# All projections of a core's own 64 tokens read raw float32 weights with 64 stationary columns, in place of weights split in two parts

### Which function is being tuned?

```python
h = x + 0.5 * swiglu(rmsnorm(x), w1_gate, w1_up, w1_down)          # FFN 1
p = rmsnorm(h) @ w_in            # q | k | v | fourier | gate_f | gate_a
y_f = Re(FFT2(fourier part)) @ w_fourier_branch                    # over positions and 128 channels
y_a = axial rotary attention(q, k, v) @ w_attn_branch              # 16 heads on 4 key heads
h = h + (sigmoid(gate_f) * y_f + sigmoid(gate_a) * y_a) @ w_out
h = h + cross_attention(rmsnorm(h), rmsnorm(mem)) @ w_co           # 4 heads, 256 memory rows
h = h + 0.5 * swiglu(rmsnorm(h), w2_gate, w2_up, w2_down)          # FFN 2
out = rmsnorm(h)
```

### Which lines change?

Every unit is multiplied raw: `piece` is what `piece_native` was. So the 25 chunks of the units up to co are no longer split; of the chunks from 38 on only k, v, f0, f1, ck0, ck1 and cv are (`SPLIT`), all by ACT and DVE, and `low_weights` is gone. The units' stationary operands (`x_own`, `a_own`, `o_own`, `co_own`) are plain float32 with 64 columns, written in one step, and out and cq read `scaled` directly: `m_own` and the steps `o_low`, `a_low`, `merged_high`, `merged_low`, `own_low` and the cross copy in `own_norm` are gone. POOL makes `x_own` as one product of `h_own` and the gain, in place of two copies. From k on only two of the four `w_hi` buffers are used; the other two become `raw` buffers at chunk 45 and 46, and the places at which further `raw` buffers join the ring are new.

```diff
-FIRST_NATIVE = FIRST["ffn2_0"]
+OF_UNITS = {c for _, pieces, _ in UNITS for c, *_ in pieces}
+SPLIT = [c for c in range(N_CHUNKS) if c not in OF_UNITS]
...
-SLOT, BEFORE = places(RING, {FIRST["q1"]: 1, FIRST["ga1"] + 1: 1, FIRST["ya1"]: 1, FIRST["ya1"] + 1: 2,
-                             FIRST["ck0"]: 1, FIRST_NATIVE + 9: 2, FIRST_NATIVE + 11: 5}, N_CHUNKS)
+SLOT, BEFORE = places(RING, {FIRST["gf0"]: 3, FIRST["yf0"]: 1, FIRST["ck0"]: 2, FIRST["out"] + 3: 2,
+                             FIRST["cq"]: 1, FIRST["ffn2_0"] + 13: 4})
...
-POOL_LO = [FIRST["f1"], FIRST["ga0"], FIRST["ga0"] + 1, FIRST["out"] + 1, FIRST["cv"]]
...
-        x_own = at("x_own", [P, D_TILES, 2 * OWN], 0, F32R)
+        x_own = at("x_own", [P, D_TILES, OWN], 0)
...
-            nc.gpsimd.tensor_copy(x_own[:, :, 0:OWN], bits(x_hi[:, :, 0:OWN])).then_inc(S["x_own_made"], 1)
-            nc.gpsimd.tensor_copy(x_own[:, :, OWN:], bits(x_lo[:, :, 0:OWN])).then_inc(S["x_own_made"], 1)
+            tt(x_own[:, :, :], h_own[:, :, :], gain[:, G_MIX, :].unsqueeze(2).to_broadcast([P, D_TILES, OWN]),
+               ALU.mult).then_inc(S["x_own_made"], 1)
...
-            for c in POOL_LO[:3]:
-                low_weights(c)
...
-            for c in POOL_LO[3:]:
-                low_weights(c)
...
-            pe.wait_ge(*lo_ready(c))
-            out = unit_bank(u)[:, col0:col0 + width]
...
-                nc.tensor.matmul(out, stack[:, k, :], w_hi[HI_SLOT[c]][:, s], start=k == 0, stop=False)
-                last = nc.tensor.matmul(out, stack[:, k, :], w_lo[SLOT[c]][:, s], start=False,
-                                        stop=k == k_tiles - 1)
...
-                piece(U["out0"], i, [("m_lo", 1, 0), ("m_lo", 2, 4)])
+                piece(U["out0"], i, [("merged", 1, 0), ("merged", 2, 4)])
...
-            piece(U["cq"], 0, [("own_lo", 1, 0)])
+            piece(U["cq"], 0, [("own_gained", 1, 0)])
```

More of the change, by code:

```diff
@@ L121, with places @@
 LAST_CHUNK = [pieces[-1][0] for _, pieces, _ in UNITS]
-FIRST_NATIVE = FIRST["ffn2_0"]
+OF_UNITS = {c for _, pieces, _ in UNITS for c, *_ in pieces}
+SPLIT = [c for c in range(N_CHUNKS) if c not in OF_UNITS]
+NTH_SPLIT = {c: n for n, c in enumerate(SPLIT)}
 KIB = 1024
 RING = 6
-def places(count, extra, chunks):
+def places(count, extra):
     slot, before, free = [], [], [(b, None) for b in range(count)]
-    for c in range(chunks):
+    for c in range(N_CHUNKS):
         free[0:0] = [(count + i, None) for i in range(extra.get(c, 0))]
@@ L346, in lo_ready @@
         def lo_ready(c):
-            by_pool = sum(p <= c for p in POOL_LO)
-            return (S["pool_lo_made"], by_pool) if c in POOL_LO else (S["lo_made"], c + 1 - by_pool)
+            return S["lo_made"], NTH_SPLIT[c] + 1
         def chunk_cols(c):
@@ L358, in product @@
             return nc.tensor.matmul(out, a[1], b[0], start=False, stop=stop)
-        UNIT_STACK = {"q": x_own, "gf": x_own, "ga": x_own, "yf": a_own, "ya": o_own, "out": m_own, "cq": x_own,
+        UNIT_STACK = {"q": x_own, "gf": x_own, "ga": x_own, "yf": a_own, "ya": o_own, "out": scaled, "cq": scaled,
                       "co": co_own, "ffn2_": scaled, "down2_": ff_own}
@@ L726, in o_high @@
                 for e, rows in ((0, LOW), (1, HIGH)):
-                    copy(o_own[rows, 2 * g:2 * g + 2, 0:OWN], source[:, :, e, :]).then_inc(S["o_hi"], 1)
+                    copy(o_own[rows, 2 * g:2 * g + 2, :], source[:, :, e, :]).then_inc(S["o_out"], 1)
             def z_high():
@@ L795, in _ @@
             hi_through(ya1)
-            def merged_high(n):
-                act.wait_ge(S["merged"], n + 1)
-                s = slice(4 * n, 4 * n + 4)
-                copy(m_own[:, s, 0:OWN], scaled[:, s, :]).then_inc(S["m_hi"], 1)
             def own_norm(tag, half):
-                at, s = 2 * OWN_NORM[tag] + half + 1, slice(4 * half, 4 * half + 4)
+                s = slice(4 * half, 4 * half + 4)
                 act.wait_ge(*taken_at(OWN_NORM_AFTER[tag] + half))
                 nc.scalar.activation(own_sq[:, s, :], h_own[:, s, :], ACT.Square).then_inc(S["own_squared"], 1)
-                if tag == "cross":
-                    act.wait_ge(S["own_gained"], at)
-                    copy(x_own[:, s, 0:OWN], scaled[:, s, :]).then_inc(S["own_hi"], 1)
             def own_root(tag, cols):
@@ L855, in _ @@
             for e, rows in ((0, LOW), (1, HIGH)):
-                copy(co_own[rows, :, 0:OWN], source[:, :, e, :]).then_inc(S["co_hi"], 1)
+                copy(co_own[rows, :, :], source[:, :, e, :]).then_inc(S["co_out"], 1)
             unit_out(U["co0"])
@@ L1113, in pt_low @@
                       pt_hi[:, :, s]).then_inc(S["pt_lo"], 1)
-            def o_low(g):
-                dve.wait_ge(S["o_hi"], 2 * g + 2)
-                source = pv_bank.rearrange("p (d e t) -> p d e t", e=2, t=OWN)
-                for e, rows in ((0, LOW), (1, HIGH)):
-                    minus(o_own[rows, 2 * g:2 * g + 2, OWN:], source[:, :, e, :], o_own[rows, 2 * g:2 * g + 2, 0:OWN])\
-                        .then_inc(S["o_lo"], 1)
             def z_low():
@@ L1217, in own_gain @@
                    ALU.mult).then_inc(S["own_gained"], 1)
-            def own_low(tag, half):
-                s = slice(4 * half, 4 * half + 4)
-                dve.wait_ge(S["own_hi"], 2 * OWN_NORM[tag] + half + 1)
-                minus(x_own[:, s, OWN:], scaled[:, s, :], x_own[:, s, 0:OWN]).then_inc(S["own_lo"], 1)
             def own_column(tag):
@@ L1271, in _ @@
                 .then_inc(S["c_pt"], 1)
-            dve.wait_ge(S["co_hi"], 2)
-            source = pv_bank.rearrange("p (d e t) -> p d e t", e=2, t=OWN)
-            for e, rows in ((0, LOW), (1, HIGH)):
-                minus(co_own[rows, :, OWN:], source[:, :, e, :], co_own[rows, :, 0:OWN]).then_inc(S["co_lo"], 1)
             for half in range(2):
@@ L1391, in _, with piece @@
             project_new(ps_a, FIRST["k"], 1)
-            def piece_native(u, i, ready=()):
+            def piece(u, i, ready=()):
                 _, pieces, k_tiles = UNITS[u]
@@ L1397, in piece_native @@
                 c, k0, nk, col0, width, before = pieces[i]
-                if i == 0:
+                if i == 0 and u >= 2:
                     pe.wait_ge(S["unit_out"], u - 1)
@@ L1611, in _ @@
             combine(U["ga1"])
-            unit(U["yf0"], [("a_lo", 1, 0)])
+            unit(U["yf0"], [("a_out", 1, 0)])
             unit(U["yf1"])
@@ L1650, in own_stat @@
                     last.then_inc(S["own_stat"], 1)
-            unit(U["ya0"], [("o_lo", 2 * (g + 1), 2 * g) for g in range(N_KV)], between=lambda: combine(U["yf1"]))
+            unit(U["ya0"], [("o_out", 2 * (g + 1), 2 * g) for g in range(N_KV)], between=lambda: combine(U["yf1"]))
             unit(U["ya1"], between=lambda: combine(U["ya0"]))
@@ L1691, in _ @@
             last.then_inc(S["c_pv"], 1)
-            unit(U["co0"], [("co_lo", 2, 0)])
+            unit(U["co0"], [("co_out", 2, 0)])
             unit(U["co1"])
```

107 lines of the change are left out of this document (29 added, 78 removed).

### What did one profiled run look like?

How to read it: one execution, slowest core, us unless ns; L and a number is a source line. 1 busy time by engine, 2 the same in 40 slices (tenths; PEclk the granted TensorE clock), 3 DMA queues, 4 the chain that set the end, 5 groups by cost and what they waited for, 6 DMA issues and landing times.

```text
span 640.8 us, 7268 instructions; the slowest of 8 cores (630.5 to 640.8 us)
## 1 busy us (share of the span) xinstructions
PE 596.1 (93%) x3082; PEld 485.6 (76%) x3082; DVE 322.8 (50%) x318; ACT 225.7 (35%) x253; POOL 104.7 (16%) x53
## 2 busy tenths in 40 slices
PE   3899999999999999999999999879699869899996
PEld 2688888888888888888888886769697758776643
DVE  4863454344223252534255567997767795321201
ACT  4542322133122031312124445648369655310011
POOL 4100000000000000000000020985608942000000
PEclk9999999999999999999999999779799968899998
DMA  8953222222333231312124239754338999799991
GB/s 191 313 184 102 95 89 76 58 91 99 103 125 121 95 132 65 107 41 83 42 82 144 94 108 307 275 197 154 110 127 227 345 319 324 236 317 336 344 357 41
DMA packets 17888, 106.63 MB, mean 166 GB/s; under 512 B 2368, under 2 KB 2880, under 8 KB 7360
## 3 DMA queue, kind: packets, MB, share of 16 engines
q1 hardware_dynamic: 16992, 103.39, 48.7%
q10 hardware_dynamic: 864, 2.78, 1.3%
HBM read 105.90 MB, written 0.26 MB: 166 GB/s over the span
## 4 chain that ended last, share of the span: by engine, by line
PE 76%; DVE 9%; DMA 7%; POOL 5%; ACT 1%; SPq 1%; issue 1%; DVEq 0%; POOLq 0%
PE ps_b L1406 9%; PE ps_a L356 7%; PE ps_a L358 7%; PE ps_a L357 7%; PE ps_b L356 6%; PE ps_b L358 6%; PE ps_b L357 6%; DMA raw<-stream 6%; PE ps_d L358 3%; PE ps_d L356 3%; PE ps_d L357 3%; PE ps_c L358 3%; PE ps_c L356 3%; PE ps_c L357 3%; PE ps_d L1450 3%; DVE w_lo L892 2%
## 5 line engine op out<-in xcount | busy, mean ns | idle before, releaser
L892 DVE TENSOR_TENSOR w_lo<-raw,w_hi 128x2048 fp32r<-128x2048 f32 (+4 forms) x68 | 143.4, 2123 | 13.6 <-ACT w_hi L549 13.6
L549 ACT ACTIVATE w_hi<-raw 128x2048 fp32r<-128x2048 f32 (+4 forms) x73 | 121.1, 1671 | 57.8 <-PE ps_c L358 21.4
L356 PE MATMUL ps_a<-x_hi,w_hi 128*128 128x512 f32 x192 | 76.5, 399 | 11.3 <-DVE x_lo L911 11.3
L357 PE MATMUL ps_a<-x_lo,w_hi 128*128 128x512 f32 x192 | 75.8, 395 | 0.0
L358 PE MATMUL ps_a<-x_hi,w_lo 128*128 128x512 f32 x192 | 75.7, 394 | 0.0
L356 PE MATMUL ps_b<-x_hi,w_hi 128*128 128x512 f32 x176 | 69.0, 392 | 1.7 <-DVE w_lo L892 1.7
L358 PE MATMUL ps_b<-x_hi,w_lo 128*128 128x512 f32 x176 | 68.5, 389 | 0.0
L357 PE MATMUL ps_b<-x_lo,w_hi 128*128 128x512 f32 x176 | 68.5, 389 | 0.0
L445 POOL COPY h_own<-h 128x512 f32<-128x512 f32 x1 | 1.1, 1065 | 358.3 <-DVE h L1005 358.3
L892 DVE TENSOR_TENSOR up_t<-ps_b,row_factor 128x1024 f32<-128x1024 f32 x11 | 13.5, 1225 | 76.5 <-PE ps_b L358 76.5
L356 PEld LDWEIGHTS ps_a<-x_hi,w_hi 128*128 128x128 f32 x192 | 36.7, 191 | 19.4 <-issue 11.9
(11 more groups left out here) (233 smaller groups left out, 1110.7 us busy)
## 6 DMA issues: line engine op xcount, KB each, us to landing
raw<-stream SPq DMA_DIRECT2D x80, 1024.0 KB, 12.7
raw<-stream SPq DMA_DIRECT2D x8, 768.0 KB, 4.2
raw<-stream SPq DMA_DIRECT2D x8, 640.0 KB, 3.8
raw<-stream SPq DMA_DIRECT2D x8, 512.0 KB, 21.9
h<-xT SPq DMA_DIRECT2D x4, 512.0 KB, 8.2
raw<-stream SPq DMA_DIRECT2D x4, 256.0 KB, 7.9
mem_early<-memT ACTq DMA_DIRECT2D x1, 1024.0 KB, 19.9
mem<-memT ACTq DMA_DIRECT2D x1, 1024.0 KB, 8.2
```

The costliest lines, as they stand in the source:

```text
L356: nc.tensor.matmul(out, a[0], b[0], start=start, stop=False)
L357: nc.tensor.matmul(out, a[0], b[1], start=False, stop=False)
L549: return nc.scalar.activation(out, in_, ACT.Copy, scale=scale)
L892: return nc.vector.tensor_tensor(out, a, b, op)
```

### How long did it take before?

| | us |
|---|---|
| median of 3 runs | 643.78 (643.46 to 662.77) |
| the profiled execution, its own time | 642.63 |
| its span on the slowest core (core 5) | 640.8 |
| the other cores' spans | 630.5 to 638.2 |
| PE busy | 596.1 (93%) |
| DVE busy | 322.8 (50%) |
| ACT busy | 225.7 (35%) |
| POOL busy | 104.7 (16%) |

### What was expected?

DVE's order of work was taken to bound the middle stage at a dozen places, PE everywhere else. Terms 5 + 6.0 + 2.6 + 8.1 + 0 = 21.7 us off 642.63 gave 620.9, taken as 621 us; range 608 to 634.

### What happened to the run time?

Faster: a run takes 4.3% less time than it did.

The changed kernel takes 0.9565 of the time of the kernel before, 95% interval [0.9532, 0.9598]: about 28 us less. Its executions took 615.41 and 616.61 us, the latter with the profile shown here; before, in the same session, 643.46 to 644.81. Left out everywhere are executions in which cores of a die ran at a lower granted clock throughout (here two of 635 us, and 662.77 for the kernel before), and in the stage tables such cores of a profiled run (two in `a_slot`, four in `a_cv_mem`). The forecast was 621, with a range of 608 to 634.

What follows compares the result with a forecast made beforehand.

Steps and rivals of the forecast that it cites:

- A: Up to the first scores: waits behind VectorE's subtractions shrink by 5 us; ends 2, if GpSimd's sums hold, and 8.0.
- B: Second pair of probabilities: the 4.8 us wait, scaling slowed inside GpSimd's low parts, and 1.2 of low clock go; 6.0 us.
- C: Fourier and attention branches: PE's waits for `w_lo` (1.2) and `y_fourier` (1.4) go; 2.6 us.
- D: Into the out projection: waits for `m_own` (4.0) and `unit_sb` (2.1) and 2.0 of low clock go; 8.1 us.
- E: Cross attention: `x_own`'s wait and half of `co_own`'s go, a new 1.7 us wait for cv comes; net 0.
- Low clock: Clock loss behind the waits for `probs` (1.2 us) and into out (2.0) goes; perhaps 2 us more gain left uncounted.
- The stream: Weight loads to the end: last landing at 599 at 332 GB/s, its use at 610.7; binds under 307 GB/s.
- second rival: FFN 2: the stream becomes its bound, at 290 GB/s, giving 630 us; chance 8%.
- PE's own work: Units: raw products cost PE the same or 0.1 to 0.2 us less each; counted as 0 over twelve units.
- Third rival: Units q to co: row halves don't run side by side, 0.45 us more a tile, 43 us, 664; chance 3%.
- Fourth rival: Waits only change their name: A held at 2, low clock stays, E costs 2; gain about 12 us, 632; chance 15%.
- the list of what would show it: Signs: k to co idle near 8 us, scaling 0.49, cv wait 1.5 to 2.5, units 3.6, FFN 2 without PE idle.

Runs made afterwards that it cites:

- a_slot: The changed kernel with one more raw buffer from gf0 on, taken from the high-part buffers; ratio 0.958 to the kernel before.
- a_cv_mem: The changed kernel with the memory's sums moved off GpSimd and cv split ahead of out0's additions, without an extra raw buffer; ratio 0.9512.
- b_nolow: The kernel before without GpSimd's low parts and any low part for the 25 unit chunks; PE's second products reread the high part; ratio 0.9699.
- a_mem: The changed kernel with the memory's squares on ScalarE and their sum over the tiles on PE, instead of GpSimd; ratio 0.9548.
- b_pool2: The kernel before with the first three of GpSimd's low parts (f1, both of ga0) given to VectorE; ratio 0.993.
- b_nopool: The kernel before with all five of GpSimd's low parts given to VectorE; ratio 0.9846.
- a_cv: The changed kernel with cv's split moved ahead of out0's additions, on ScalarE and VectorE; ratio 0.9566.
- a_halves: The changed kernel with units ahead of FFN 2 sending the first half of k tiles to low rows, the second to high, not alternating; ratio 0.9856.
- a_all: The changed kernel with the memory's sums off GpSimd, cv split ahead of out0's additions and one more raw buffer; ratio 0.9554.

### Why was the prediction right, and which of its steps missed?

The forecast of 621 stands against 615.4 and 616.6; in the profiled executions the gain was 26.0 us and 21.7 had been summed. That VectorE's order of work held the middle stages, and that PE's own products would cost the same, is what the runs show. Two terms were mis-sized, the low clock and the stream, and one cause was put to the wrong engine; that errors of both signs met in the sum is luck. Step by step, core 5 of before against core 2 of the changed kernel, each counted from its own copy:

**A, 5 us: measured 5.5** (59.10 to 53.62), the mean over the cores 5.3. Size right, and so is the cause for most of it: b_nolow takes only the units' subtractions away and shortens this stage by 4.2 us, near the 4.9 that I read off two of them. GpSimd's sums, which I had as the low bound of 2 us, don't take this gain away but hold what is left: the first scores now come a fixed 31 to 32 us behind their start, and a_mem gains 2.9 us more by moving them.

**B, 6.0, and C, 2.6: measured 10.3 in scores to memory keys** (72.63 to 62.35). The wait that I priced was there and went, as did the low clock, and the stage is PE's alone now. The attribution was wrong: I put B to GpSimd's three low parts making the scaling 3.72 us instead of 0.49. b_pool2 restores the 0.49 on four cores and b_nopool on seven, and the stage shortens by 0.9 and 1.9 us; b_nolow, which takes VectorE's subtractions of unit weights away, gives 9.0 more. Long scaling and late low part were two faces of one thing, more work for VectorE in that stretch than fits.

**D, 8.1, and E, 0: measured 11.5** (49.44 to 37.90); up to the end of out's products D is 10.3 and E, behind them, 1.3. Core 5 had the longest such stage of the kernel before; over the cores it gave 9.2 us, 3.8 of them with b_nopool and 4.1 more with b_nolow. The memory chain moved as worked out: the gating of `y_fourier` ends at 489.1 (490.5 forecast) and the low parts of the memory take 1.28 us as the median. Low clock behind small waits is in this surplus. E's new wait for cv came as described, 2.7 us instead of 1.7, and a_cv shows that it has a companion of 1.8 us in low clock. So E is 4.6 us worse than it need be and still better than nothing, which I had not expected.

**Low clock, 3.2 us in the sum: the largest mis-sized term.** The sum has 18.5 us of waits and 3.2 of low clock, 1.2 in B and 2.0 in D, with perhaps 2 more uncounted. The stretch of the earlier trace rows, on core 2 of the changed kernel, with PE alone:

```profile
375.00:529.90 154.90, 143.77 (x929) 0.97 0.80 251
```

Of the 27.8 us that it is shorter, 15.3 are PE's idle time (26.4 to 11.1) and 12.5 its busy time (156.3 to 143.8), with the granted clock up from 0.90 to 0.97; over the cores, from the own copy on, 17.7 and 7.9. So the waits were priced some 3 us too high and what the clock gives back some 9 too low. Such a mean is a mixture of the two levels, 1.2 and 2.4 GHz: behind f0's wait of 6.2 us the products of 256 columns start 0.21 us apart, further on in the same run of products 0.12. Cheaper products are not the reason: b_nopool and b_nolow have the same ones, and on core 2 the same stretch reads

```profile
377.10:550.91 173.81, 151.98 (x917) 0.94 0.74 248
```

in b_nopool and

```profile
373.88:529.95 156.07, 143.96 (x918) 0.97 0.78 264
```

in b_nolow. The mean of 0.90 stood in the earlier trace rows; I priced the clock only in the two stretches behind the longest waits.

**The stream, "11 us later than it can be there": the other mis-sized term.** The last load landed at 605.3 on core 2, 6.3 us later than the 599 forecast, and the products came sooner than the sum said. Both ate the margin. The rate of 332 GB/s was read over 60 us in mid-stream; after the restart it was 237 to 282 for 40 us, with a DMA share of 0.85 to 0.99, and 313 over the whole. The margin also needed the products at the forecast's pace, while the three stages gave 27.3 us on core 2, 5.6 more than the sum. FFN 2 with down, 73.9 us before on core 5, is 76.9 on core 2: 2.0 us are waits for the stream, and 1.7 go with this row of its clock,

```profile
530.00:535.00 5.00, 5.00 (x38) 0.66 1.00 339
```

where core 0 shows 1.00 in the same stretch and has the stage in 72.4. Core 5 of before has 73.9 as well, so this loss is not new; the wait is. About 1 us more I could not place. My second rival, the stream as the bound of FFN 2, thus happened in part, on five of eight cores, for 0.9 to 3.6 us, inside a forecast that said FFN 2 would be without PE idle.

**PE's own work, 0: right.** b_nolow against the changed kernel leaves 0.3 us in the second stage and 1.3 in the third, with all else that they differ in. **Third rival, +43 us:** not the case, and a_halves shows that its premise would cost 1.77 us a unit, not 3.6. By the Trainium skill, FP8 and Floating Point Precision, TensorE Precision Notes, float32 takes four passes through the array. I had read that as twice the time of the split pair, if nothing runs side by side; out of turn a tile takes 0.67 us against 0.45 in turn, a factor of 1.5 and not 2. **Fourth rival, waits change their name:** it did happen in part: with the stream, with cv's wait, and with f0's low part, for which PE waited 3.9 us before and 6.2 now. The low clock behind the other waits went with them.

Of the list of what would show it: the idle time from k to co is 11.1 us on core 2, not 8, as f0's wait of 6.2 is longer than reckoned; scaling, out0, cv's wait and units of 3.58 us are as forecast. Two of the signs of a wrong forecast came true: PE waits for `raw` in FFN 2, and while the first scores come at 429.2 on core 2, they come before 429, at 424.2 to 426.3, on four other cores.

### What carries over to other kernels?

A busy share tells little about what an engine holds: VectorE was busy for three quarters of the middle stages, and taking 20 of its subtractions away turned stages that varied by 3.7 and 5.6 us from core to core into ones that agree to 0.2 us. A wait of PE costs more than its length: in the middle stages each 2 us of idle time that went took about 1 us of busy time at low clock with it. When a change makes the compute shorter, count the stream from where it last stood still for want of a buffer, at the rate that it has there and not at its best; a gain upstream of that restart moves the stream too (a_mem), a gain behind it can be given back (3.0 of 4.6 us in a_cv). And a buffer is not free because it seems idle: ask which engine's next step needs it, as a_slot shows.

### What did the hardware show that I had not expected?

Products of 512 columns into 64 rows take 0.45 us a k tile when low and high rows take turns and 0.67 when they don't: the turn is worth a third of the time, not half.

Small elementwise steps of VectorE take much longer beside GpSimd's: 1.28 us alone, 3.29 beside the memory's sums, for the same 128x1024. In the 128x512 steps the factor is larger still, on core 2 of the changed kernel beside the rotary products:

```profile
408.98 2.79 DVE L860 TENSOR_TENSOR head_c<-head_c,head_a 128x512 f32<-128x512 f32 x1
411.80 2.73 DVE L991 SCALAR_TENSOR_TENSOR head_b<-head_c,head_b 128x512 f32<-128x512 f32 x1
```

against 0.69 us in a_all, where GpSimd had nothing to do at that moment (core 0):

```profile
413.43 0.69 DVE L857 TENSOR_TENSOR head_c<-head_c,head_a 128x512 f32<-128x512 f32 x1 [0.85 <-ACT head_c L612]
414.16 0.69 DVE L988 SCALAR_TENSOR_TENSOR head_b<-head_c,head_b 128x512 f32<-128x512 f32 x1
```

A DMA share near 1.00 does not mean one rate: with it the same queue moved 256 GB/s at 490 to 500 us and 381 at 590 to 600. What made it slow after the restart, the cores restarting together (between 454.6 and 461.5 us, each by its own time) or the order in which the loads lie in memory, was not tried and stays open. By the Trainium skill, DMA: Bandwidth & Descriptors, Where 436 GB/s comes from, some 358 GB/s is what a core gets from memory; most stretches here lie below it. The one of 381 lies above, and there the measurement decides.
